# RWKV triangular inverse: 64x64 diagonal-quadrant products split by output columns into two 64x32 tiles

### What does this kernel compute?

```python
def wkv_scan(s0, r, w, k, v, z, b, reverse):
    def step(S, inp):
        r_t, w_t, k_t, v_t, z_t, b_t = inp
        sz = jnp.einsum('bhvk,bhk->bhv', S, z_t)
        S = S * w_t[:, :, None, :] + sz[..., None] * b_t[:, :, None, :] + v_t[..., None] * k_t[:, :, None, :]
        return S, jnp.einsum('bhvk,bhk->bhv', S, r_t)

    s_fin, ys = lax.scan(step, s0, xs, reverse=reverse)
...
y_f, s_f = wkv_scan(s0[:, 0], rh, heads(w[:, :, 0]), ..., False)
y_b, s_b = wkv_scan(s0[:, 1], rh, heads(w[:, :, 1]), ..., True)
```

### Which lines change?

In `diagonal`, each 64x64x64 product becomes two products of the same 64 rows of contraction, each with 32 columns of the stationary operand, so each gives 32 of the 64 output partitions. Both stream the same 64-column moving operand. The four tiles of one head sit at (row, column) (0, 0), (64, 64), (0, 32) and (64, 96) of the array and are issued in that order. The results land where they did. The last matmul of the call still carries the semaphore increment. `mm` is the matmul instruction of the tensor engine; nothing outside `diagonal` changes.

```diff
@@ -1480,8 +1480,12 @@
 
                     b = psum[order.open(pe, (name, l, step))] if bank is None else bank
                     for s4 in range(4):
-                        for c in range(2):
-                            ins = quarter(b[:, at_ + width * s4:at_ + width * s4 + width], lhs(s4), rhs(s4), c, c)
+                        out, left, right = b[:, at_ + width * s4:at_ + width * s4 + width], lhs(s4), rhs(s4)
+                        for half in range(2):
+                            for c in range(2):
+                                rows, at32 = slice(HD * c, HD * c + HD), 32 * half
+                                ins = mm(out[HD * c + at32:HD * c + at32 + 32], left[rows, at32:at32 + 32], right[rows], start=True,
+                                         stop=True, tile_position=(HD * c, HD * c + at32))
                     if last:
                         end(ins)
                     return b
```

### What does the profiler show before the change?

One profiled execution on the slowest core, in us unless ns is written; L12 is line 12 of the kernel. 1 busy time (PEld: TensorE's weight loads), 2 busy tenths in 40 slices (PEclk: granted clock), 3 DMA queues, 4 the chain that ended last, 5 costly groups with the idle time before them and its releaser, 6 DMA issues.

```text
span 2154.0 us, 49919 instructions
## 1 busy us (share of the span) xinstructions
PE 2004.7 (93%) x21362; PEld 1833.3 (85%) x21362; DVE 1148.5 (53%) x2290; ACT 768.2 (36%) x1332; POOL 355.1 (16%) x413
## 2 busy tenths in 40 slices
PE   4999998889999999999899898889889999999995
PEld 3888688876899999999899688886689899899995
DVE  3202755453767666764502565443566666666664
ACT  4331443431521122121622344331344454444542
POOL 2233315510000000000233225430000101010110
PEclk8999989999999999999999989999899999999998
DMA  9343020000244433442122020000266576566675
GB/s 341 118 141 117 6 79 7 5 3 25 93 157 157 157 106 130 157 157 99 46 79 81 3 78 10 4 4 1 100 230 211 196 229 223 182 215 222 201 226 184
DMA packets 180438, 257.32 MB, mean 119 GB/s; under 512 B 9168, under 2 KB 119200, under 8 KB 180032
## 3 DMA queue, kind: packets, MB, share of 16 engines
q1 hardware_dynamic: 175216, 237.84, 31.8%
q0 software_dynamic: 4992, 16.13, 3.1%
HBM read 239.79 MB, written 16.78 MB: 119 GB/s over the span
## 4 chain that ended last, share of the span: by engine, by line
PE 82%; DVE 9%; issue 3%; DMA 2%; ACT 2%; SPq 1%; POOL 0%; DVEq 0%; POOLq 0%; ACTq 0%
PE bank L1105 58%; PE bank L1433 9%; PE bank L1676 6%; PE bank L1422 1%; PE bank L1374 1%; PE bank L1010 1%; PE bank L1052 1%; DMA arena<-in_mod_w 1%; DVE arena L2821 1%; DVE arena L2765 1%; PE bank L1399 1%; DMA ring<-in_w_in 1%; DVE arena L2717 1%; PE bank L1362 1%; SPq L902 1%
## 5 line engine op out<-in xcount | busy, mean ns | idle before, releaser
L1105 PE MATMUL bank<-g_hi,w_hi 128*128 128x224 f32 (+1 forms) x1376 | 393.6, 286 | 10.1 <-issue 6.2
L1105 PE MATMUL bank<-g_lo,w_hi 128*128 128x224 f32 (+1 forms) x1376 | 391.6, 285 | 0.0
L1105 PE MATMUL bank<-g_hi,w_lo 128*128 128x224 f32 (+1 forms) x1376 | 390.9, 284 | 0.0
L2557 DVE TENSOR_TENSOR w_lo<-ring,w_hi 128x1024 fp32r<-128x1024 f32 x192 | 232.3, 1224 | 132.7 <-ACT w_hi L2233 122.9
L1105 PE MATMUL bank<-proj 128*128 128x320 f32 (+1 forms) x1184 | 283.5, 327 | 18.5 <-DVE proj L2294 18.5
L1433 PE MATMUL bank<-arena 64*64 64x64 f32 (+1 forms) x8640 | 262.7, 227 | 32.5 <-issue 17.9
L1433 PEld LDWEIGHTS bank<-arena 64*64 64x64 f32 x8640 | 247.2, 134 | 47.3 <-issue 23.7
L1105 PEld LDWEIGHTS bank<-g_hi,w_hi 128*128 128x128 f32 x1376 | 264.5, 192 | 12.7 <-issue 7.4
L1105 PEld LDWEIGHTS bank<-g_lo,w_hi 128*128 128x128 f32 x1376 | 264.5, 192 | 0.2
L1105 PEld LDWEIGHTS bank<-g_hi,w_lo 128*128 128x128 f32 x1376 | 264.5, 192 | 0.0
L2233 ACT ACTIVATE w_hi<-ring 128x1024 fp32r<-128x1024 f32 x192 | 201.7, 1057 | 128.1 <-PE bank L1105 113.8
(11 more groups left out here) (311 smaller groups left out, 2989.4 us busy)
## 6 DMA issues: line engine op xcount, KB each, us to landing
ring<-in_moe_w SPq DMA_DIRECT2D x100, 1024.0 KB, 7.1
ring<-in_ffn_w SPq DMA_DIRECT2D x30, 1024.0 KB, 9.3
ring<-in_mod_w SPq DMA_DIRECT2D x28, 1024.0 KB, 6.3
arena<-in_mod_w SPq DMA_DIRECT2D x20, 1024.0 KB, 9.8
ring<-in_w_in SPq DMA_DIRECT2D x20, 1024.0 KB, 7.4
ring<-in_w_out SPq DMA_DIRECT2D x8, 1024.0 KB, 8.4
ring<-in_dft SPq DMA_DIRECT2D x4, 1024.0 KB, 6.5
ring<-in_ffn_w SPq DMA_DIRECT2D x4, 768.0 KB, 6.6
```

The lines of the kernel that those rows point to most:

```text
L1105: ins = mm(out, lhs[x], rhs[y], start=(first and i == 0), stop=(last and i == 2))
L2557: v.tensor_tensor(dst[1], src, f32(dst[0]), ALU.subtract).then_inc(s_lo2, 1)
```

### How fast was the old version?

| | |
|---|---|
| median of 3 runs | 2155.08 us (2153.41 to 2157.78) |
| the profiled execution's own time | 2155.78 us |
| its span | 2154.0 us |
| PE (TensorE matmul) busy | 2004.7 us, 93% of the span, 21362 instructions |
| PEld (TensorE weight load) busy | 1833.3 us, 85% |
| DVE / ACT / POOL busy | 1148.5 / 768.2 / 355.1 us |
| instructions in the span | 49919 |

### What did the forecast say?

The prediction took TensorE to bound the kernel where the change acts; 20 us of matmul issue, 10 us of issue gaps and 2 to 5 us of tile switching, about 32 us in sum, led to 2184 us, range 2145 to 2230 us.

### Faster or slower?

Slower: a run takes 6.1% more time than it did.

The changed kernel takes 2287.61 us (median of 4 runs, 2287.25 to 2287.99), the kernel before took 2154.27 us beside it. The ratio is 1.0613, 95% interval 1.0593 to 1.0632: 133 us slower.

What follows compares the result with a forecast made beforehand.

Steps and rivals of the forecast that it cites:

- its 32 us: Whole kernel: the forecast's total added time, from 20 us of matmul issue, 10 us of gaps and 2 to 5 us of tile switching.
- What bounds the kernel there: Diagonal products: TensorE bounds; in 348 to 444 us it waits 9.0 us for issue, under 4 us for VectorE and ScalarE.
- The array's work stays the same: Diagonal products: streamed columns stay 64, instructions double; four column groups at 60 ns give 15 ns per matmul, exactly the old time.
- The cost of an instruction: Diagonal products: issue limits a matmul to 18 ns, so 10,240 records take 174 to 184 us instead of 154, 20 us more.
- The issue gaps: TensorE's instruction stream: 12 gaps in 96 us, about 0.75 us each, grow by half: about 14 more, 10 us.
- Changes of tile shape: TensorE around the diagonal products: going between 64x64 and 64x32 tiles some 40 times may add 2 to 5 us.
- The way to the other side: Diagonal products: 32-column weight loads cut the period to about 50 ns, 25 us go, about 2130 us; faster by over 0.2%: 0.22.

### Why was the prediction wrong?

The forecast was 2184 us, within 2145 to 2230 us. It had the side right and the size wrong: 30 us slower was forecast, 133 us came. Its sum is loose as well, but by little: 10,240 products at 17 to 18 ns are 20 to 30 us more than 154 us, of which it took the 20, and 2155 us with its 32 us are 2187 us.

**What bounds the kernel there: right in part.** The prediction said that TensorE bounds the inverse and that the waits for VectorE and ScalarE are small. That holds in the kernel before. But it took "TensorE" to mean the array. Behind the array stood a second limit with hardly any room: the supply of instructions. In the diagonal stretches before, a weight load and its matmul cost 29 to 32 ns in the array, and instructions for one pair arrive every 31 ns. Over a whole round of a pair of steps the kernel before was at that second limit already: from the end of one issue gap (348.52 us) to the end of another (372.40 us) TensorE has 1536 records, that is six blocks of 256, in 23.88 us, or 3.98 us per block. The inverse used its instructions a little more slowly than they can come, and the four-quadrant products behind it used up the lead.

**The array's work stays the same: right.** The prediction reckoned that splitting the weight columns keeps the streamed columns, so that four column groups give 15 ns per matmul and twice as many matmuls. Inside its bursts the changed kernel runs at 14 ns, and TensorE's busy time rose by 7.6 us only. A kernel with the same 64x32 tiles and the same streamed columns, but one matmul for two heads (both heads then share one stationary operand, a constant identity, and the inverse is not computed), took 2152.5 us against 2153.7 us before.

**The cost of an instruction: the step that failed.** The prediction took 18 ns for a weight load and matmul, from a stretch of 80 products on all four quadrants that lasted 1.4 us, and concluded 20 us more. Those 80 products are fewer than the 128 of one block of 256 instructions. The whole four-quadrant stretch around them has 220 products in 4.0 us (367.47 to 371.45 us), less than two blocks, and an issue gap of 0.94 us stands right behind it: it ran on instructions that had come ahead, and was paid for afterwards. Over a long stretch the rate is another: the changed kernel shows bursts of 126 to 128 matmuls in 1.8 us, then about 2 us of idle time with nothing to wait for but the next instructions, at a period of 3.99 us. That is 31 ns per pair. Its 1024 pairs per pair of steps need 8 x 3.99 = 31.9 us, measured 32.8 us; before, 512 pairs needed 4 x 3.99 = 16.0 us of instructions, hidden under 18.9 us. Ten pairs of steps, each 32.8 us in place of 18.9 us, make it 139 us, measured 133 us.

**The issue gaps: seen, but their size missed by ten.** The prediction saw the gaps of about 0.75 us and let their number grow with the instructions: 14 more of the same length, 10 us. But such a gap in the inverse is a remainder, the block's period less the time that the array takes to use it up. As the array's time per block falls from 128 x 30 ns = 3.8 us to 1.8 us, the gap grows from nearly nothing to over 2 us. Measured were 119 us in 80 gaps of the inverse, and 126 us more of issue waits in all. The row was there before: 125 diagonal matmuls from 348.52 us, a short gap, and the next stretch at 352.63 us, which is 4.1 us for one block. The Trainium skill ("Runtime: NRT & Kernel Launch", section "Instruction fetch mechanics") states the block as 16 KiB or 256 instructions, and the 40 added packets of 16 KB for 10,240 added instructions agree. It also says that fetching is hidden because instructions are issued more slowly than they are filled in; the 119 us of gaps here contradict that for small tiles.

**Changes of tile shape, 2 to 5 us: about right.** The prediction allowed 2 to 5 us for some 40 changes between 64x64 and 64x32 tiles. The changed kernel has 20 of them, two in each pair of steps. In the trace of the changed kernel the first 64x32 matmul starts 148 or 149 ns after the last 64x64 one at all ten places; at the same places of the kernel before it is 3 to 52 ns. On the way back it is 199 or 200 ns at nine places of ten, against 99 or 100 ns before; at the tenth an issue gap stands between. An estimate from these starts is 0.2 us for each pair of steps, 2 to 3 us in all, and no more than that of the 133 us. The kernel with 64x32 tiles and half the instructions changes shape as often and is equal to the one before within 0.3%. The Trainium skill ("TensorEngine Tiling (Array Packing)", section "Key Properties") says that a change of tiling mode drains TensorE; the longer spacing at these places agrees.

**The way to the other side.** The prediction named a shorter period of a quadrant, thanks to 32 weight columns in place of 64, as what could make the change a gain of 25 us. The period of a 64x32 tile in the bursts is 4 x 14 = 56 ns, against 60 ns of a quadrant: shorter, but not the 50 ns that it reckoned with. The array could have given back a few microseconds, and the instruction supply didn't let it.

The main cause, outright: the change doubles the instructions of the inverse and makes each half as long for the array, so the blocks of 256 instructions, of which one comes every 4 us, set the pace, and TensorE idles 119 us in the inverse for want of instructions. The same tiles and columns in half as many instructions take 2152.5 us (without computing the inverse), the changed kernel 2287.6 us. What was not tried is a kernel in which the instructions alone are added and the array's work stays at full clock. The one that came near it, with the moving columns split, ran at half the clock and took 2391.4 us. That the gaps end with the arrival of a block is shown by the trace of the changed kernel: all 76 idle times over 0.5 us before these products end 1.18 to 1.56 us after the end of a 16 KB packet of the instruction queue. Why the packets of a long stretch don't come closer than about 4 us apart stays open.

### What carries over to other kernels?

Before splitting small matmuls, compare the time that the array needs for 256 instructions (128 weight loads with their matmuls, here) with the shortest period at which blocks of them arrive in a long stretch, 4 us in this kernel: below about 31 ns per pair a faster array buys only longer gaps. Splitting by output columns keeps the streamed columns and doubles the instructions, so it can't win where that limit is near; joining two products that share a stationary operand goes the right way. The rate of a short stretch, one or two blocks long, says nothing on a stretch of several blocks.

### What did the runs show of the hardware that was not expected?

- A long stretch of TensorE instructions got 256 of them per 3.99 us (64 per us), with the DMA queues otherwise quiet (9 GB/s from 360 to 392 us).
- TensorE went on 1.18 to 1.56 us after the end of a 16 KB packet of the instruction queue, in all 76 idle times over 0.5 us before the split products, and between them it had run through 256 instructions or a multiple of them.
- A change from 64x64 to 64x32 tiles took 148 ns from one matmul's start to the next, where it was 3 to 52 ns in the kernel before, and the change back 199 ns where it was 99 ns.
- With 64x64 weights and only 32 moving columns per load the granted clock fell to 0.50 for long stretches (1.2 GHz), where the same products with 64 moving columns kept 1.00; a matmul then cost 52 ns (372 to 385 us) in place of 30 ns.
- Two 64x32 tiles in each half of the array's rows ran side by side at no loss: 14 ns per matmul of 64 columns, 28 ns of 128.
